# A transformer step on eight cores: norm sums with tokens on partitions, the last sum shared by three engines, and sample values in batches of four

### What is the reference?

```python
def rmsnorm(x, g):
    y = x * lax.rsqrt(jnp.mean(x * x, axis=-1, keepdims=True) + EPS)
    return y * g

def trunk_layer(x, p, mixer, ...):
    h = rmsnorm(x, g_mix_pre)
    q, k, v, u = split(jnp.einsum("btd,de->bte", h, w_in))      # 1024 -> 4 x 512
    attn, pool, state = mixer(q, k, v, u)                       # banded attention | causal pooling
    mix = jnp.einsum("bte,ed->btd", concatenate([attn, pool]), w_out)
    x = x + rmsnorm(mix, g_mix_post)                            # norm 0
    hf = jnp.einsum("btd,df->btf", rmsnorm(x, g_ff_pre), w_ff1) # norm 1
    ff = jnp.einsum("btf,fd->btd", jnp.square(jax.nn.relu(hf)), w_ff2)
    x = x + rmsnorm(ff, g_ff_post)                              # norm 2
    gate = jax.nn.sigmoid(jnp.einsum("btd,de->bte", x, w_ple_gate))
    ple = gate * jnp.einsum("btp,pd->btd", p, w_ple)
    x = x + rmsnorm(ple, g_ple_post)                            # norm 3
    return x, state
```

### What was edited?

Values: the sample products of four contraction tiles stand together behind tile 3 and behind tile 7, and count two weight tiles as used at once. The first half tile of weights is rounded by VectorE instead of ScalarE, with a semaphore of its own. Norms 0, 2 and 3: each tile of squares is the stationary operand and a column of ones the moving one, so that the sums have tokens on partitions (128 in one column, the 4 sample tokens in a second); root and reciprocal go over these two columns, and two products of the broadcast column with the identity lay the result out as a row on all partitions, in PSUM (`row`), where VectorE reads it. For norm 0 ScalarE copies the row to `rs` for GpSimd. Last sum: tiles 4 to 7 are added in PSUM by products with the identity and copied out by ScalarE, tiles 0 to 3 stay with VectorE, and GpSimd has no part. The declarations of the new tile `r_tok` (two columns) and of the semaphores are cut.

```diff
@@ -80,7 +80,7 @@
 
 PIECES = ((0, 1), (1, 2), (2, 4), (4, 6), (6, 8))
 
-Y_PIECES, Y_POOL = ((0, 2), (2, 4), (4, 5)), (5, 8)
+Y_TENSOR, Y_VECTOR = ((4, 6), (6, 8)), ((0, 4),)
 
 SETS = ((0, 3), (3, 6), (6, 7), (7, 8))
 
...
@@ -298,6 +301,10 @@
         def over_tokens(g, m0, m1):
 
             return vec[:, g, m0:m1].unsqueeze(2).to_broadcast([P, m1 - m0, OWN])
+
+        def row_of(n):
+
+            return rf[:, :] if n == 1 else ps[:, SUM_BANK, ROW:ROW + OWN]
 
         def over_tiles(row, n):
             return row.unsqueeze(1).to_broadcast([P, n, OWN])
@@ -312,7 +319,8 @@
         OUT_BANK = ((6, 7, 5, 2), (5, 0, 1, 6), (6, 7, 5, 0))
         HID_BANK = (2, 3, 6, 7, 0, 1)
         PLE_BANK = (0, 1, 2, 3)
-        SUM_BANK = 4
+        SUM_BANK, ROW = 4, 8
+        Y_BANK = (2, 3)
 
 
         def set_end(i, g):
@@ -401,11 +409,17 @@
             sp.wait_ge(u_out, 32)
             for r in range(W_OUT + EARLY + PARTS, W_END):
                 load(r)
-            for n, (lo, hi) in enumerate(Y_PIECES):
+
+            def store_y(lo, hi):
+                sp.dma_start(y_t[:, lo:hi, :], xb[:, lo:hi, :]).then_inc(y_out, 16)
+
+            sp.wait_ge(y_copied, 1)
+            store_y(*Y_TENSOR[0])
+            for n, piece in enumerate(Y_VECTOR):
                 sp.wait_ge(y_put, n + 1)
-                sp.dma_start(y_t[:, lo:hi, :], xb[:, lo:hi, :]).then_inc(y_out, 16)
-
-            sp.wait_ge(y_out, 16 * (len(Y_PIECES) + 1))
+                store_y(*piece)
+
+            sp.wait_ge(y_out, 16 * (len(Y_TENSOR) + len(Y_VECTOR)))
             sp.wait_ge(k_out, 32 * PAIRS)
             sp.wait_ge(v_out, 16 * (1 + PAIRS))
 
@@ -426,12 +440,14 @@
             def token_tile(t):
                 return slice(C_KEYS + P * t, C_KEYS + P * (t + 1))
 
-            def sample_values(k):
-
-                pe.wait_ge(sample_gained, k + 1)
-                for j in range(PAIRS):
-                    dims = slice(D_ATTN * (k % 2) + P * j, D_ATTN * (k % 2) + P * (j + 1))
-                    mm = pe.matmul(ps[quarter_rows(j), KEY_TILES, 0:P], xg_s[:, k, :], w_raw[slot_of(W_V + k // 2)][:, dims], start=(k == 0), stop=(k == KT - 1))
+            def sample_values(ks):
+
+                pe.wait_ge(sample_gained, ks[-1] + 1)
+                for k in ks:
+                    w = w_raw[slot_of(W_V + k // 2)]
+                    for j in range(PAIRS):
+                        c = D_ATTN * (k % 2) + P * j
+                        mm = pe.matmul(ps[quarter_rows(j), KEY_TILES, 0:P], xg_s[:, k, :], w[:, c:c + P], start=(k == 0), stop=(k == KT - 1))
                 return mm
 
 
@@ -451,7 +467,7 @@
                 first, last = k == 0, k == KT - 1
                 w_hi, w_lo = w_part[s + 1][:, half], wv_part[:, k, :]
 
-                pe.wait_ge(wv_high, k + 1)
+                pe.wait_ge(wv_high if k else wv_first_high, max(k, 1))
                 t0 = 0
                 if k == 0:
                     t0 = FIRST_TILES
@@ -468,8 +484,6 @@
                 for t in range(t0, KEY_TILES):
                     pe.matmul(ps[:, t, :], xs[:, k, 0, token_tile(t)], w_hi, start=first, stop=False)
 
-                if not last:
-                    sample_values(k)
                 pe.wait_ge(x_low, k + 1)
                 for t in range(t0, KEY_TILES):
                     pe.matmul(ps[:, t, :], xs[:, k, 1, token_tile(t)], w_hi, start=False, stop=False)
@@ -478,10 +492,8 @@
                     mm = pe.matmul(ps[:, t, :], xs[:, k, 0, token_tile(t)], w_lo, start=False, stop=last)
                     if last:
                         mm.then_inc(v_mm, 1)
-                if last:
-                    mm = sample_values(k)
-                if k % 2:
-                    mm.then_inc(w_used, 1)
+                if k % 4 == 3:
+                    sample_values(range(k - 3, k + 1)).then_inc(w_used, 2)
 
             def keys(j, quarter):
 
@@ -695,19 +707,37 @@
                     mm = pe.matmul(ps[:, SUM_BANK, 0:OWN], ones[:, :], t, start=(first and n == 0), stop=(last and n == len(tiles) - 1))
                 return mm
 
+            def token_sums(t, first, last):
+
+                pe.matmul(ps[:, SUM_BANK, 0:1], t[:, OWN_S:OWN], ones[:, 0:1], start=first, stop=last, skip_group_check=True)
+                return pe.matmul(ps[0:OWN_S, SUM_BANK, 1:2], t[:, 0:OWN_S], ones[:, 0:1], start=False, stop=last, skip_group_check=True)
+
             def post_sums(i, n):
 
                 if n:
                     pe.wait_ge(norm_root, n)
                 pe.wait_ge(post_sq, 4 * i + 3)
-                sums([sq[:, 6, :]], True, False)
+                token_sums(sq[:, 6, :], True, False)
                 pe.wait_ge(post_sum, 3 * i + 3)
-                sums([sq_sums[:, 3, :]], False, False)
+                token_sums(sq_sums[:, 3, :], False, False)
                 if i < 2:
                     pe.wait_ge(post_sq, 4 * i + 4)
                 else:
+                    unscaled(0)
                     pe.wait_ge(last_sq, 1)
-                sums([sq[:, 7, :]], False, True).then_inc(norm_mm, 1)
+                token_sums(sq[:, 7, :], False, True).then_inc(norm_mm, 1)
+
+            def row(n):
+
+                pe.wait_ge(norm_inv, n + 1)
+                pe.matmul(ps[:, SUM_BANK, ROW:ROW + OWN_S], r_tok[0:OWN_S, 1:2].to_broadcast([OWN_S, P]), ident[0:OWN_S, 0:OWN_S], start=True, stop=True)
+                pe.matmul(ps[:, SUM_BANK, ROW + OWN_S:ROW + OWN], r_tok[:, 0:1].to_broadcast([P, P]), ident[:, :], start=True, stop=True).then_inc(row_mm, 1)
+
+            def unscaled(n):
+
+                lo, hi = Y_TENSOR[n]
+                pe.wait_ge(ple_put, 4)
+                pe.matmul(ps[:, Y_BANK[n], 0:(hi - lo) * OWN], ident[:, :], xa[:, lo:hi, :], start=True, stop=False)
 
             def opened(clears, base, out, count, right, ready):
 
@@ -721,6 +751,7 @@
 
             post_sums(0, 0)
             embed(0, 0)
+            row(0)
             embed(0, 1)
 
 
@@ -734,7 +765,7 @@
                 if m == 8:
 
                     pe.wait_ge(n_sum, 2)
-                    pe.wait_ge(norm_root, 1)
+                    pe.wait_ge(rs_put, 1)
                     sums([sq_sums[:, 0, :], sq_sums[:, 1, :]], True, True).then_inc(norm_mm, 1)
                     pe.wait_ge(ple_put, 2)
                 if m >= 12 and m % 2 == 0:
@@ -759,6 +790,7 @@
 
             post_sums(1, 2)
             embed(1, 0)
+            row(2)
             embed(1, 1)
 
 
@@ -767,6 +799,11 @@
                 arrived(W_GATE + m)
                 tile_part(W_GATE + m, out_at(2, m), lambda k: xa[:, k, :], range(KT), True, True, False)
             post_sums(2, 3)
+            unscaled(1)
+            row(3)
+            for n, (lo, hi) in enumerate(Y_TENSOR):
+                pe.wait_ge(y_scaled, n + 1)
+                pe.matmul(ps[:, Y_BANK[n], 0:(hi - lo) * OWN], ident[:, :], yg[:, lo:hi, :], start=False, stop=True).then_inc(y_mm, 1)
 
         @block.scalar
         def _(act):
@@ -792,10 +829,10 @@
                 r = W_V + k // 2
                 half = slice(D_ATTN * (k % 2), D_ATTN * (k % 2 + 1))
                 def split_values():
-                    act.wait_ge(first_half_in if k == 0 else raw_in[slot_of(r)], 16)
+                    act.wait_ge(raw_in[slot_of(r)], 16)
                     copy(w_part[slot_of(r) + 1][:, half], w_raw[slot_of(r)][:, half]).then_inc(wv_high, 1)
 
-                if k != 1:
+                if k > 1:
                     split_values()
                 lo = 0
                 if k == 0:
@@ -888,30 +925,35 @@
                     act.wait_ge(w_used, set_end(i, g))
                     act.activation(tiles_of(sq, g), set_bank(i, g), ACT.Square).then_inc(post_sq, 1)
 
-            def norm(n, out):
+            def norm(n):
                 act.wait_ge(norm_mm, n + 1)
-                root(out[:, :], ps[:, SUM_BANK, 0:OWN]).then_inc(norm_root, 1)
+                if n == 1:
+                    root(rf[:, :], ps[:, SUM_BANK, 0:OWN]).then_inc(norm_root, 1)
+                else:
+                    root(r_tok[:, :], ps[:, SUM_BANK, 0:2]).then_inc(norm_root, 1)
 
             def put_embedding(n):
                 act.wait_ge(ple_mm if n % 2 == 0 else w_used, n // 2 + 1 if n % 2 == 0 else W_PLE[n // 2] + 1)
                 copy(two(ple, n), in_bank(PLE_BANK[n], 2)).then_inc(ple_put, 1)
 
             out_squares(0)
-            norm(0, rs)
+            norm(0)
             put_embedding(0)
             put_embedding(1)
+            act.wait_ge(g_put, len(PIECES))
+            copy(rs[:, :], row_of(0)).then_inc(rs_put, 1)
 
             for q in range(2):
                 act.wait_ge(x1_put, q + 1)
                 act.activation(sq[:, 4 * q:4 * q + 4, :], xb[:, 4 * q:4 * q + 4, :], ACT.Square).then_inc(n_sq, 1)
-            norm(1, rf)
+            norm(1)
             for p in range(FT // 2):
                 act.wait_ge(hid_relu, p + 1)
                 act.activation(two(hid, p), hr[p % 2][:, :, :], ACT.Square).then_inc(hid_put, 1)
```

(62 more changed lines are left out.)

### What does the profiler show before the change?

The page is one execution under the profiler, slowest core; times in us unless marked ns, Lnnn a source line. Parts: engine busy times, 40 slices in busy tenths (PEclk is TensorE's granted clock), DMA queues, the critical chain, the costliest instruction groups (busy, mean ns, idle before and its releaser), DMA issues.

```text
span 268.0 us, 4829 instructions; the slowest of 8 cores (266.8 to 268.0 us)
## 1 busy us (share of the span) xinstructions
PE 257.4 (96%) x2089; PEld 240.9 (90%) x2089; DVE 82.5 (31%) x181; ACT 65.7 (25%) x126; POOL 27.7 (10%) x42
## 2 busy tenths in 40 slices
PE   7999999999999999999999999999999999999980
PEld 7677779999989888998999999999999999998970
DVE  1599426015444425019114111110000000206156
ACT  5596116013314334322112111110000000003150
POOL 3153000000910000110700000000000000000003
PEclk9999999999999999999999999999999999999995
DMA  6999599985745739999999999999999994000002
GB/s 147 255 313 282 158 237 283 304 299 163 184 98 179 209 68 274 298 320 342 324 345 336 296 310 332 343 323 338 334 309 312 345 322 163 4 0 2 0 0 81
DMA packets 21956, 61.87 MB, mean 231 GB/s; under 512 B 4112, under 2 KB 6672, under 8 KB 21680
## 3 DMA queue, kind: packets, MB, share of 16 engines
q1 hardware_dynamic: 21648, 61.34, 73.2%
q10 hardware_dynamic: 288, 0.23, 0.3%
HBM read 60.30 MB, written 1.26 MB: 230 GB/s over the span
## 4 chain that ended last, share of the span: by engine, by line
PE 92%; DVE 3%; DMA 1%; ACT 1%; issue 0%; DVEq 0%; ACTq 0%
PE ps L630 33%; PE ps L757 21%; PE ps L508 6%; PE ps L415 4%; PE ps L475 4%; PE ps L417 4%; PE ps L416 4%; PE ps L469 4%; PE ps L478 3%; PE ps L537 2%; PE ps L567 2%; PE ps L552 1%; DMA vec<-vecs 1%; DVE rs L1092 1%; PE ps L434 1%; PE ps L695 1%
## 5 line engine op out<-in xcount | busy, mean ns | idle before, releaser
L630 PE MATMUL ps<-xg,w_raw 128*128 128x132 f32 x512 | 58.0, 276 | 0.4 <-DVE xg L942 0.4
L630 PEld LDWEIGHTS ps<-xg,w_raw 128*128 128x128 f32 x512 | 57.7, 190 | 0.6 <-DVE xg L942 0.6
L757 PE MATMUL ps<-hid,w_raw 128*128 128x132 f32 x512 | 57.8, 276 | 0.0
L757 PEld LDWEIGHTS ps<-hid,w_raw 128*128 128x128 f32 x512 | 57.7, 190 | 0.0
L415 PE MATMUL ps<-xs,w_part 128*128 128x336 f32 x64 | 21.2, 331 | 0.0
L417 PE MATMUL ps<-xs,w_part 128*128 128x336 f32 x64 | 20.3, 317 | 0.0
L416 PE MATMUL ps<-xs,w_part 128*128 128x336 f32 x64 | 20.2, 316 | 0.0
L1153 POOL TENSOR_TENSOR yg<-yg,rs 128x528 f32<-128x528 f32 (+1 forms) x3 | 3.8, 1271 | 141.9 <-DVE rs L1092 128.6
L889 ACT ACTIVATE sq<-ps 128x396 f32<-128x396 f32 (+1 forms) x8 | 3.1, 391 | 61.3 <-PE ps L757 55.4
L1126 DVE SCALAR_TENSOR_TENSOR hr<-ps,rf 128x264 f32<-128x264 f32 x16 | 6.7, 432 | 35.5 <-PE ps L630 35.3
L508 PE MATMUL ps<-xg_own,w_raw 128*128 128x132 f32 (+1 forms) x128 | 16.3, 289 | 0.0
(11 more groups left out here) (124 smaller groups left out, 279.0 us busy)
## 6 DMA issues: line engine op xcount, KB each, us to landing
w_raw<-w_stream SPq DMA_DIRECT2D x97, 512.0 KB, 15.6
bias<-bias_p SPq DMA_DIRECT2D x8, 320.0 KB, 4.5
x_raw<-x_t SPq DMA_DIRECT2D x7, 346.0 KB, 10.2
kc<-cache_k SPq DMA_DIRECT2D x1, 1024.0 KB, 8.8
vc<-cache_v SPq DMA_DIRECT2D x1, 1024.0 KB, 13.3
xa<-x_t SPq DMA_DIRECT2D x1, 528.0 KB, 16.1
w_raw<-w_stream SPq DMA_DIRECT2D x2, 256.0 KB, 5.4
inv<-inv_n SPq DMA_DIRECT2D x1, 296.0 KB, 13.7
```

Of the source, the lines that this page charges most:

```text
L630: mm = pe.matmul(out, w[:, k, :], right(k), start=(first and k == ks[0]), stop=(last and k == ks[-1]), skip_group_check=shared)
L757: mm = pe.matmul(out_at(1, m), w[:, k, :], hid[:, f, :], start=(f == 0), stop=(f == FT - 1))
```

### How long did it take before?

| | |
|---|---|
| median of 3 runs | 270.09 us (269.25 to 312.33) |
| profiled execution | 269.85 us, span of its slowest core 268.0 us |
| spans of the eight cores | 266.8 to 268.0 us, granted clock 0.988 to 0.994 |
| TensorE (PE) busy | 257.4 us, 96% of the span |
| VectorE, ScalarE, GpSimd busy | 82.5, 65.7, 27.7 us |
| chain that ended last | PE 92%, DVE 3%, DMA 1%, ACT 1% |
| DMA | 61.87 MB, mean 231 GB/s |
| last products of the sums of norm 3, end | 260.48 us |
| last sum on VectorE, end | 265.69 us |

### What happened to the run time?

New time over old: 1.0257, so slower.

The change made the kernel slower: 277.15 us, the median of six runs, against 270.07 us, also of six, and a ratio of 1.0257 with a 95% interval of 1.0211 to 1.0303. The cores spanned 271.4 to 274.7 us in the profiled run, against 266.8 to 268.0 before. Runs far above these (295.13 us after, 312.33 us before) are disturbed ones, and neither the ratio nor the times of the experiments, where one or two runs of each kernel remain, count them.

A forecast was written before the change was run, and what follows sets the result against it. TensorE was taken to set the time, its waits almost all matmuls. Values -1.75, wait +3.5, norms about nothing and end -1.3 gave +0.45, or 270.5 us, put at 270.9 for the key tile's splitting; range 267.2 to 273.5 us.

The forecast's parts named there:

- the price of that wait: Values: weight tiles counted only at contraction tiles 3 and 7 delay the loads; the sum took +3.5 us for it.
- TensorE would wait 2 to 4 us, about 3, for the fourth query tile: Query products: tile lands at about 54.7 to 56.5 us, behind 3.4 MB of other loads; TensorE reaches it at 52.5.
- The half microsecond that was allowed for a later tile: Behind the fourth query tile: perhaps half a microsecond more of waiting for a later tile or key tile.
- The values would gain 1.75 us: Values: 1.2 us from fewer switches behind fp32 sample products, and about 0.55 us from an earlier first product.
- The two parts that were counted: Values: eight switches become two, 6 x 0.2 = 1.2 us; first weight copy on VectorE starts products about 0.55 us sooner.
- The norms 0 and 2 would come out even: Norms 0 and 2: TensorE's gap of 0.43 us each closes, the layout product costs 0.35; about nothing.
- The end would give back 1.3 us: End: reciprocal from 0.99 to about 0.1 us, layout product and handover give back 0.5, last sum about 0.9 sooner.

### Why the prediction missed the time

The prediction was 270.9 us, within 267.2 to 273.5, and 0.92 for a difference within 2%. The kernel took 277.15 us, 2.6% more than before. That the kernel would be slower, and that a wait for the fourth query tile would make it so, was forecast; the size was not. The step that failed is the price of that wait: the wait itself was put at 3 to 3.5 us and was 6.6 on the slowest core, and the slower products behind it, 2 us there, were not in the sum.

**The main cause.** The sample products in batches of four count the third weight tile as used only behind k = 7 instead of k = 5. The load that waits for this count, that of the third query tile, stands in SyncE's queue ahead of both caches, the tables and the last query tile, so that all of them went out some 7 us later (the first cache load at 39.09 us instead of 32.60, the fourth query tile at 45.76 instead of 38.62), while the DMA engines moved 2 GB/s from 32 to 40 us. With this one load moved behind the others, and nothing else changed, the kernel took 269.9 us instead of 277.15. The Trainium skill, "DMA: Bandwidth & Descriptors", in its section "Anatomy of one DMA — SWDGE (gpsimd) path", says that DMA engines do not wait on semaphores and that any such wait happens on the issuing sequencer before dispatch. The trace agrees: SyncE waited for the sample products, 14.3 us at the longest, before it issued the load, and from 32 to 38 us the DMA engines moved nothing.

**TensorE would wait 2 to 4 us, about 3, for the fourth query tile: right in kind, too small.** It waited 4.1 to 6.6 us, by core. TensorE came to the tile at 51.57 us on the slowest core (58.17 less 6.60) and not at 52.5, because the values had gained more; and the tile landed at 58.1 and not by 56.5. The forecast reckoned 3.9 MB up to and with this tile; by the rates of its trace the slowest core's DMA engines moved some 4.9 MB from 38.6 us until it landed, so by this estimate about 1 MB of the loads issued behind it passed before it was whole. On other cores it landed at 55.3 to 56.8, so the cores differ by 3 us, and the time goes by the slowest of them. A wait set by transfers has to be reckoned for the worst core. The half microsecond that was allowed for a later tile did not come: from the end of the pooling products to the end of the output products it took 57.2 us before and after.

**Only the wait itself was counted: this is the term that was left out.** The granted clock fell from 1.00 to 0.50, the lower of its two levels (1.2 GHz against 2.4), during the wait on seven cores and 0.4 us behind its end on the eighth, and was back at 1.00 only some 3 to 6 us after the products had resumed. The 80 products behind the wait took 12.55 to 13.98 us; with the wait filled by unneeded products they took, on seven cores, 10.87 to 11.20 at full clock. That is 1.7 to 3 us more, which the sum had at nothing. The Trainium skill, "TensorE: Matmul & The Clock Gate", in its section "HAM oscillation — how this bites in real kernels", describes a wait for a DMA after which the next tile starts cold. This case agrees on seven cores, which resumed at 0.50; on the eighth the clock read 1.00 for another 0.4 us.

**The values would gain 1.75 us: they gained more.** The first key product starts 2.6 us sooner on the slowest cores (38.51 against 41.08), and 1.6 to 3.6 us core by core. The two parts that were counted are there: passes without an fp32 product ahead take 1.17 us instead of 1.36, and the first products of the stage start 0.3 us sooner on these cores. Most of the rest stands in the chains and was left out of the sum: two batches of sample products take 1.01 us each where eight groups took 0.36 each, 0.8 us less. What is left lies in part in the start on the core that was read before, whose first products ran slower than those of some other cores (1.05 us for a pair at L463, 0.73 on core 0). The larger gain made the wait longer, since TensorE reached the missing tile sooner.

**The norms 0 and 2 would come out even: each costs 0.5 us.** The layout product, which spreads the result over all partitions, was put at 0.35 us and takes 0.73. The half for the four sample tokens costs 0.31 us, nearly as much as the one for 128 (0.42): its weight load of 128 columns took 0.29 us on four partitions against 0.30 on 128, where one of four columns took 0.09. It pays for a gap of 0.43 us that is closed, and three pairs of token sums take 1.1 us where three sums took 0.88. A kernel with only the norms and the last sum changed took 270.5 us, 0.5 more than before; the kernel before spread as widely (269.25 to 270.19 us), so it is the stretches of the traces that show the cost.

**The end would give back 1.3 us: it gives 0.7, and 0.2 where the clock falls.** The kernel with only the norms and the last sum changed shows the parts. The reciprocal fell from 0.98 to 0.17 us, nearly as forecast, and the last scaling and sum with its stores took 5.0 us instead of 5.8, as forecast. But the layout product with its handovers took 0.9 us and not 0.5. In the changed kernel's slowest core the clock read 0.50 from 270 us on, and the identity products that add the last pieces in PSUM took 2.13 us instead of 1.16.

**The sum, on the slowest core of each kernel.** Values -2.7 (the first query product starts at 46.01 instead of 48.75), the stretch of query and pooling products +8.6 (6.6 of wait, 2.0 of slower products), norms +1.0, the end -0.2: +6.7 us, which is the difference of the spans, 274.7 less 268.0. Against the forecast sum of +0.45 (values -1.75, wait +3.5, norms 0, end -1.3) that is -1.0 in the values, +3.1 in the wait, +2.0 in the products behind it, +1.0 in the norms and +1.1 at the end: the wait and its clock are 5.1 of the 6.2 us that were missed, and the larger gain of the values hid 1.0 of the rest.

### What carries over to other kernels?

When consecutive work is batched, ask what its signals release, and what stands behind that release in an in-order queue: here some 2 us saved in the values cost 7.2, and one load in another place undid it. Put loads that need no signal ahead of the ones that do. A wait of TensorE as long as these (4 to 7 us) is to be priced as the wait plus the products at half clock behind it, on the worst core.

A norm's reciprocal over two columns saves 0.8 us (0.17 instead of 0.98), but its layout on all partitions costs 0.73 on TensorE, and where other products already hide most of the longer chain nothing is won.

### What was not expected of the hardware?

TensorE paid 1.7 to 3 us behind a wait of 4 to 7 us, in products at the lower clock. In the run with 18 unneeded products in the wait, remaining waits of 0.6 to 2.1 us left the clock at 1.00 on all the cores that had one of this length, and one of 2.7 us did not.

A layout product with four partitions and four columns took 0.31 us, beside 0.42 us for one with 128 partitions and 128 columns: the small one saves 0.11.

A switch from fp32 products to fp32r ones costs 0.2 us: a pass of five fp32r products took 1.36 us behind sample products and 1.16 to 1.17 elsewhere, one pass of 1.38 us on one core aside.
